# Two DeepNorm layers on one core: closing norm and output by column halves, first tile in quarters, lists straight from the counts

## What was changed

- The closing norm writes x in four pieces (row block by column half) instead of two, and each piece is transposed, split and multiplied, or stored, on its own.
- In layer 0 the first half of the first weight tile arrives as two quarters, the first ahead of the second row block of x; VectorE rounds the first quarter, ScalarE the second. Eight matmuls on zeros run before the first transpose.
- The first load of tables moves from behind tile 0 to behind tile 2.
- A one-element activation loads Exp or Sigmoid ahead of the wait for its data.
- The counts carry an offset of -512 for a row's own expert, so that the first lists compare the counts directly; the product that made positions is left out, and a copy of the counts follows after the lists.

```diff
@@ -33,6 +33,8 @@
 SLOTS = 32
+MARK = 512
+assert MARK >= 2 * SEQ
 QUAD = P // SLOTS
@@ -128,6 +130,7 @@
     counting = np.concatenate([i[:, None] < i[None, :], np.ones((P, P))], axis=1).astype(f)
+    counting[i, i] = -MARK
     put("counting", (counting.view(np.uint32) >> 16).astype(np.uint16).view(f))
@@ -137,7 +140,7 @@
     put("iota", np.arange(SLOTS))
-    put("place", np.arange(SLOTS) + 1)
+    put("place", np.arange(SLOTS) - MARK)
     put("passes", np.arange(SEQ // SLOTS) * SLOTS)
...
@@ -458,8 +462,10 @@
-            for t in range(TT):
+            def load_row(t):
                 sp.dma_start(x[:, t, :], x_in[0, t * P:(t + 1) * P, :]).then_inc(row_in[t], 16)
+
+            load_row(0)
             for l in range(DEPTH):
@@ -474,18 +480,24 @@
                     if i == 0:
-                        half = KC // 2
-                        sp.dma_start(slot(0, w)[:, 0:half, :], src[:, 0:half, :]
-                                     ).then_inc(start_half_in, 16)
+                        half, quarter = KC // 2, KC // 4
+                        if l == 0:
+                            sp.dma_start(slot(0, w)[:, 0:quarter, :], src[:, 0:quarter, :]
+                                         ).then_inc(start_in[0], 16)
+                            sp.dma_start(slot(0, w)[:, quarter:half, :], src[:, quarter:half, :]
+                                         ).then_inc(start_in[1], 16)
+                            load_row(1)
+                        else:
+                            sp.dma_start(slot(0, w)[:, 0:half, :], src[:, 0:half, :]
+                                         ).then_inc(start_in[0], 16)
                         sp.dma_start(slot(0, w)[:, half:, :], src[:, half:, :]
                                      ).then_inc(tile_in[0], 16)
-                        if l == 0:
-                            load_table(TAB["ident"])
                     else:
                         sp.dma_start(slot(i % RAW, w), src).then_inc(tile_in[i % RAW], 16)
-                    if i == 2 and l > 0:
-                        used(2, 3, 4, 5)
-                        load_table(MIXER_TAB)
+                    if i == 2:
+                        if l > 0:
+                            used(2, 3, 4, 5)
+                        load_table(MIXER_TAB if l > 0 else TAB["ident"])
@@ -542,9 +554,10 @@
             for t in range(TT):
-                sp.wait_ge(x_ready, 1).then_inc(x_ready, -1)
-                sp.dma_start(out[0, t * P:(t + 1) * P, :], x[:, t, :]).then_inc(out_in, 16)
-            sp.wait_ge(out_in, 16 * TT)
+                for c in (slice(0, NB), slice(NB, 2 * NB)):
+                    sp.wait_ge(x_ready, 1).then_inc(x_ready, -1)
+                    sp.dma_start(out[0, t * P:(t + 1) * P, c], x[:, t, c]).then_inc(out_in, 16)
+            sp.wait_ge(out_in, 16 * 2 * TT)
@@ -599,10 +612,10 @@
-            def stay_warm(times, bank=bank_y[0]):
+            def stay_warm(times, bank=bank_y[0], of=ident):
                 for _ in range(times):
-                    nc.tensor.matmul(bank[:, 0:P], ident, ident, start=True, stop=True)
+                    nc.tensor.matmul(bank[:, 0:P], of, of, start=True, stop=True)
@@ -618,18 +631,23 @@
                 if l == 0:
+                    pe.wait_ge(zeroed, 1)
+                    stay_warm(8, of=tmp[:, 0, 0:P])
                     pe.wait_ge(ident_in, 16)
                     pe.wait_ge(row_in[0], 16)
-                    turn_row("XT0", x, 0)
+                    turn_half("XT0", 0, 0)
+                    turn_half("XT0", 0, 1)
+                    pe.wait_ge(x_high_ready[l], 1)
+                    pe.wait_ge(start_first, 1)
+                    sweep(0, range(0, KC // 4), x_high, wh, start=True)
+                    pe.wait_ge(start_high[l], 1)
+                    sweep(0, range(KC // 4, KC // 2), x_high, wh)
                     pe.wait_ge(row_in[1], 16)
-                    turn_row("XT1", x, 1)
-                    stay_warm(11)
-                    pe.wait_ge(x_high_ready[l], 1)
-                    pe.wait_ge(start_high[l], 1)
-                    sweep(0, lower, x_high, wh, start=True)
+                    turn_half("XT1", 1, 0)
+                    turn_half("XT1", 1, 1)
                     copied("XT0", "Prv0")
                     sweep(0, lower, x_low, wh)
-                    pe.wait_ge(x_high_ready[l], 2)
+                    pe.wait_ge(x_high_ready[l], 3)
                     sweep(1, lower, x_high, wh, start=True)
@@ -638,19 +656,27 @@
                 else:
-                    stay_warm(24)
+                    stay_warm(19)
                     pe.wait_ge(x_ready, 1).then_inc(x_ready, -1)
-                    turn_row("XT0", x, 0)
-                    stay_warm(5)
+                    turn_half("XT0", 0, 0)
+                    stay_warm(3)
+                    pe.wait_ge(x_ready, 1).then_inc(x_ready, -1)
+                    turn_half("XT0", 0, 1)
                     pe.wait_ge(x_high_ready[l], 1)
                     pe.wait_ge(start_high[l], 2)
-                    sweep(0, range(KC), x_high, wh, start=True)
+                    sweep(0, lower, x_high, wh, start=True)
                     pe.wait_ge(x_ready, 1).then_inc(x_ready, -1)
-                    turn_row("XT1", x, 1)
+                    turn_half("XT1", 1, 0)
+                    pe.wait_ge(x_high_ready[l], 2)
+                    sweep(0, upper, x_high, wh)
+                    pe.wait_ge(x_ready, 1).then_inc(x_ready, -1)
+                    turn_half("XT1", 1, 1)
+                    pe.wait_ge(x_high_ready[l], 3)
+                    sweep(1, lower, x_high, wh, start=True)
+                    pe.wait_ge(x_high_ready[l], 4)
+                    sweep(1, upper, x_high, wh)
                     copied("XT0", "Prv0")
                     sweep(0, range(KC), x_low, wh)
-                    pe.wait_ge(x_high_ready[l], 2)
-                    sweep(1, range(KC), x_high, wh, start=True)
                     copied("XT1", "Prv0")
@@ -839,11 +865,12 @@
-            def turn_row(name, src, t):
-
-                v = begin(name).rearrange("p b c -> p (b c)")
-                for k in range(KC):
-                    mm = nc.tensor.transpose(v[:, k * P:(k + 1) * P], src[:, t, k * P:(k + 1) * P],
+            def turn_half(name, t, c):
+
+                out = (banks if c else begin)(name)[:, c, :]
+                for k in range(KC // 2):
+                    j = c * KC // 2 + k
+                    mm = nc.tensor.transpose(out[:, k * P:(k + 1) * P], x[:, t, j * P:(j + 1) * P],
                                              ident)
@@ -1177,15 +1204,23 @@
-                src = take(f"XT{t}").rearrange("p b (a s) -> p (b a) s", s=P)
-                nc.scalar.activation(x_high[:, :, t * P:(t + 1) * P], src, ACT.Copy
-                                     ).then_inc(x_high_ready[l], 1)
+                for c in range(2):
+                    src = take(f"XT{t}")[:, c, :].rearrange("p (a s) -> p a s", s=P)
+                    nc.scalar.activation(x_high[:, c * KC // 2:(c + 1) * KC // 2, t * P:(t + 1) * P],
+                                         src, ACT.Copy).then_inc(x_high_ready[l], 1)
...
-                landed = tile_in[0] if b else start_half_in
+                landed = tile_in[0] if b else start_in[0]
                 act.wait_ge(landed, 16).then_inc(landed, -16)
                 nc.scalar.activation(half_tile(high, 0, NB, b), half_tile(ring, 0, NB, b), ACT.Copy
+                                     ).then_inc(start_high[l], 1)
+
+            def split_second_quarter(l):
+
+                c = slice(TILE // 4, TILE // 2)
+                act.wait_ge(start_in[1], 16)
+                nc.scalar.activation(high[:, 0, c], ring[:, 0, c], ACT.Copy
                                      ).then_inc(start_high[l], 1)
@@ -1209,7 +1244,12 @@
+            def load_function(f):
+
+                nc.scalar.activation(e4[:, 1, 0:1], e4[:, 0, 0:1], f)
+
             def exps(i):
+                load_function(ACT.Exp)
                 act.wait_ge(max_ready, 1).then_inc(max_ready, -1)
@@ -1227,6 +1267,7 @@
             def silu_gate(n):
+                load_function(ACT.Sigmoid)
                 ps = take(f"Prg{n}")
@@ -1312,22 +1353,20 @@
             act.wait_ge(warm, 1)
-            nc.scalar.activation(nmx[:, 1:2], nmx[:, 0:1], ACT.Copy)
+            nc.scalar.activation(e4[:, 0, :], nmx[:, :], ACT.Copy)
             for l in range(DEPTH):
...
                     split_x(0, l)
-                    split_start(0, l)
+                    split_second_quarter(l)
                     split_x(1, l)
                     split_start(1, l)
-                    split_high(1)
                 else:
...
                     split_x(0, l)
-                    split_high(1, (0,))
                     split_x(1, l)
-                    split_high(1, (1,))
+                split_high(1)
                 act.dma_start(rb[:, :], b_route[bass.ds(l, 1)].broadcast_to((P, RW))
@@ -1541,14 +1580,15 @@
```

(63 more changed lines are left out.)

## The program it belongs to

```python
h = layer_norm(ALPHA * x + hybrid_mixer(x, w_in, w_ret_o, w_dsa_o, w_out), ln1_g, ln1_b)
x = layer_norm(ALPHA * h + hierarchical_moe(h, ...), ln2_g, ln2_b)

# hybrid_mixer: proj = x @ w_in, split by columns into retention (4 heads), sparse attention
#   (8 heads, the 64 best keys of each row) and two sigmoid gates
merged = sigmoid(gr) * (ret @ w_ret_o) + sigmoid(ga) * (att @ w_dsa_o)
return merged @ w_out

# hierarchical_moe: best of 4 groups, then the best 2 of its 8 experts for each row
y[row] = sum(gate * ((silu(x_row @ w_gate[e]) * (x_row @ w_up[e])) @ w_down[e]))
```

## The kernel as it stood

| what | before |
|---|---|
| median of 3 runs (lowest, highest) | 1621.63 us (1621.56, 1623.05) |
| the profiled execution: its time, its span | 1617.59 us, 1615.8 us |
| TensorE busy, VectorE busy, ScalarE busy | 1301.0, 620.2, 385.0 us |
| memory traffic | 524.59 MB, 325 GB/s over the span |
| stretch 0 to 24 us: granted clock, DMA | 1.00, 331 GB/s |
| stretch 370 to 800 us (experts): granted clock, DMA | 0.82, 426 GB/s |
| one store of x rows (512 KB), issue to landing | 2.6 us |

### One profiled run, no edit

One profiled execution on the slowest core, in us unless ns is written; L12 is line 12 of the kernel. 1 busy time (PEld: TensorE's weight loads), 2 busy tenths in 40 slices (PEclk: granted clock), 3 DMA queues, 4 the chain that ended last, 5 costly groups with the idle time before them and its releaser, 6 DMA issues. The chain is left out here.

```text
span 1615.8 us, 21337 instructions
## 1 busy us (share of the span) xinstructions
PE 1301.0 (81%) x8698; PEld 888.2 (55%) x8698; DVE 620.2 (38%) x1055; ACT 385.0 (24%) x429; POOL 0.2 (0%) x4
## 2 busy tenths in 40 slices
PE   8999999999756656657799999999997556556656
PEld 7998789996312212212298987899953122212212
DVE  5788576555100100100177875865641001000102
ACT  4334644322100000001143346343220001000000
POOL 0000000000000000000000000000000000000000
PEclk9999999999978877878899999999998778788878
DMA  8455445689999999999954454366999999999996
GB/s 300 158 187 193 167 157 201 242 339 414 426 423 428 428 428 426 428 427 428 406 194 173 157 208 147 141 236 239 363 427 426 423 427 428 428 428 426 428 426 254
DMA packets 95382, 524.59 MB, mean 325 GB/s; under 512 B 5312, under 2 KB 9792, under 8 KB 65616
## 3 DMA queue, kind: packets, MB, share of 16 engines
q1 hardware_dynamic: 94560, 523.10, 80.3%
q10 hardware_dynamic: 752, 0.50, 0.1%
HBM read 522.53 MB, written 1.05 MB: 324 GB/s over the span
## 5 line engine op out<-in xcount | busy, mean ns | idle before, releaser
L995 PE MATMUL psum<-ring,aqT 128*32 128x512 f32 x1536 | 279.7, 706 | 115.5 <-PEq L983 115.5
L1625 DVE TENSOR_TENSOR w_low<-ring,w_high 128x2048 fp32r<-128x2048 f32 (+2 forms) x108 | 239.8, 2261 | 69.7 <-DVEq L1624 68.3
L1201 ACT ACTIVATE w_high<-ring 128x2048 fp32r<-128x2048 f32 (+2 forms) x108 | 198.8, 1887 | 196.8 <-ACTq L1197 179.3
L995 PE MATMUL psum<-spare,aqT 128*32 128x512 f32 x256 | 134.7, 717 | 100.4 <-PEq L1050 100.4
L1859 DVE TENSOR_TENSOR qk<-psum,qk 128x512 f32<-128x512 f32 x16 | 11.1, 692 | 482.4 <-DVEq L1858 482.4
L995 PEld LDWEIGHTS psum<-ring,aqT 128*32 128x32 f32 x1536 | 76.2, 128 | 214.3 <-issue 214.2
L995 PE MATMUL psum<-rv,tmp 128*32 128x512 f32 x240 | 123.5, 705 | 67.3 <-PEq L1077 67.3
L675 PE MATMUL psum<-x_high,w_high 128*128 128x256 f32 x512 | 146.8, 287 | 0.0
L675 PE MATMUL psum<-x_high,w_low 128*128 128x256 f32 x512 | 143.3, 280 | 0.0
L675 PE MATMUL psum<-x_low,w_high 128*128 128x256 f32 x512 | 143.2, 280 | 0.0
L595 PE MATMUL psum<-w_high,x_high 128*128 128x512 f32 (+2 forms) x352 | 137.8, 392 | 4.5 <-PEq L575 4.5
(11 more groups left out here) (254 smaller groups left out, 2280.6 us busy)
## 6 DMA issues: line engine op xcount, KB each, us to landing
ring<-in_w_gate_dram SPq DMA_DIRECT2D x56, 2048.0 KB, 33.3
ring<-in_w_in_dram SPq DMA_DIRECT2D x34, 2048.0 KB, 7.9
ring<-in_w_up_dram SPq DMA_DIRECT2D x28, 2048.0 KB, 22.2
spare<-in_w_up_dram SPq DMA_DIRECT2D x14, 2048.0 KB, 14.1
rv<-in_w_down_dram SPq DMA_DIRECT2D x12, 2048.0 KB, 30.8
rg<-in_w_down_dram SPq DMA_DIRECT2D x12, 2048.0 KB, 35.1
x_xT<-in_w_down_dram SPq DMA_DIRECT2D x12, 2048.0 KB, 39.5
ring<-in_w_down_dram SPq DMA_DIRECT2D x12, 2048.0 KB, 29.1
```

Source lines behind the costliest of these rows:

```text
L995: mm = nc.tensor.matmul(bank[s, :], lhs[:, c, s], w[:, k, n * NB:(n + 1) * NB], start=(c == 0), stop=(c == chunks - 1))
L1201: nc.scalar.activation(half_tile(high, i % HIGH, w, b), half_tile(ring, i % RAW, w, b), ACT.Copy).then_inc(high_ready, 1)
L1625: V.tensor_tensor(half_tile(low, i % RAW, w, b), half_tile(ring, i % RAW, w, b), half_tile(high, i % HIGH, w, b).bitcast(f32), ALU.subtrac ...
```

## A guess before measuring

The prediction took TensorE to bound the kernel outside the expert stages, which run at the memory's rate. Its gains, 3.0 + 1.7 + 0.4 + 0.3 = 5.4 us, gave 1616.2 us, range 1613.5 to 1619.5.

## On the chip

Faster: a run takes 0.65% less time than it did.

The changed kernel takes 1609.51 us (median of 5 runs, 1608.04 to 1611.73) against 1621.56 us before (5 runs, 1619.09 to 1623.05). The ratio is 0.9935 with a 95% interval of 0.9924 to 0.9947, so about 10.5 us less, between 8.6 and 12.3; the two medians lie 12.05 us apart, inside that interval. The profiled execution took 1608.99 us against 1617.59, its span is 1607.2 us against 1615.8: the two traces account for 8.6 us. The forecast was 5.4 us, and its lowest time, 1613.5, was still too high.

A forecast was written before the change was run, and what follows sets the result against it.

The forecast's parts named there:

- The step that failed: Exp and Sigmoid table loads on ScalarE: said to be off TensorE's path, so moving them gains nothing.
- Its own first sentence: Outside the expert stages TensorE bounds the kernel, with 2.3 us of waiting between 20 us and 372 us.
- The start: Layer 0's first tiles: TensorE begins near 6.8 instead of 10.9, tile 0 ends near 20.2; gain 3.0 us.
- The boundary between the layers: Between the layers VectorE sets the end; earlier transposes and x_low outweigh a norm about 0.5 us longer; gain 1.7 us.
- The forecast's other term: Between the layers, writing x in halves lets the first transposes start 1.4 us earlier.
- The lists: In both layers the 0.19 us list product and its wait drop out, 0.25 us each; counted as 0.4 us.
- The end: After the last product, halving the 512 KB store saves 0.6 us, the longer norm gives back 0.3; gain 0.3 us.
- The way to slower: Pauses between quarters drop TensorE's clock to 1.2 GHz, costing 11 us on 48 matmuls: 1627 us; chance of slower 0.05.

## Afterwards

### Why the prediction was wrong: a wait it counted but did not look into

Tile 0 and tile 1 are the first two weight tiles of a mixer; the router's first sum ends the mixer's share of a layer.

**Main cause.** The time fell by 10.5 us (8.6 to 12.3), and about 5 us of it come from four one-element Sigmoid activations per layer, ahead of the wait for the sigmoid's data; three of the four find another table loaded, and the 1.28 us load of the Sigmoid table then falls into the wait. With this edit alone in the kernel before, the time was 1614.37 us against 1619.18 (6.6 us less, interval 4.2 to 9.1), and the two mixers, from tile 1 to the router's first sum, took 327.16 and 327.38 us instead of 329.52 and 329.79. The changed kernel without the loads ahead gained 5.5 us instead of 10.5, and four waits of TensorE of 0.92 to 0.94 us were back.

**The step that failed.** The prediction said that function loads are off TensorE's path and bring nothing; they brought about 5 us. Its own first sentence had the evidence against it: TensorE waits 2.3 us in layer 0's mixer. Only 0.50 us of that was the wait at tile 1. The other two, of 0.93 us, came where TensorE needed the PSUM banks (in which its sums land) of the gated tile before; these were held by the chain of table load (1.28 us), sigmoid (1.02 us) and VectorE's product (1.23 us). Layer 1 had two more, of 1.23 and 0.93 us. The busy share hid them: from 150 to 220 us TensorE was busy for 68.15 of 70 us. Each round lost more than the wait shows: 15.60 against 14.43 us from one sigmoid to the next, 1.17 us, with 0.93 us of it listed as a wait.

The Trainium skill, page "ScalarE: Activation LUTs", section "What ACT_TABLE_LOAD costs", gives about 1283 ns for a load and adds about 1380 ns of drain. The load is 1.28 us in every row here, and the sigmoid before the change started at 170.54, 0.01 us after its load ended. No drain is seen there, where ScalarE had been idle, nor at the Exp load at 177.86, which began 0.02 us after an activation and was followed by the first Exp at 179.15; so here the measured load of 1.28 us is the price.

**What the loads ahead do not do.** They save no load: in the attention part ScalarE alternates between Exp and Sigmoid, with 11 loads in both kernels. The two groups of loads before, and the one after (busy time, mean ns, then idle time before them):

```profile
L1232 ACT ACT_TABLE_LOAD x6 | 7.7, 1283 | 22.0 <-ACTq L1231 22.0
...
L1217 ACT ACT_TABLE_LOAD x5 | 6.4, 1283 | 0.1
```

```profile
L1249 ACT ACT_TABLE_LOAD x11 | 14.1, 1283 | 0.2
```

Idle time of 22.0 us stood ahead of the six Sigmoid loads: ScalarE had the time to load, and spent it waiting. The Exp loads had no idle time ahead of them before, and little is left for moving them: the Sigmoid edit alone gives 4.77 of the mixers' 4.98 us.

**The start: mechanism right, size nearly.** The forecast was that quarters let TensorE begin sooner and that tables behind tile 2 let tile 1 land sooner. Forecast 3.0 us, measured 2.56. Tile 1 starts at 20.68; forecast near 20.2. The forecast took both as one effect, and the runs bear that out: with the tables back behind tile 0, tile 1 started at 23.36 behind a wait of 2.20 us, and with later tables alone at 22.54.

**The boundary between the layers: size near, engine wrong.** Forecast 1.7 us, measured 1.35. The forecast had VectorE set the end, with tile 1's low part. TensorE's timelines, before and after:

```profile
812.23 2.13 PE L615 MATMUL psum<-w_high,x_high 128*128 128x512 f32 x8
...
824.34 0.37 PE L595 MATMUL psum<-w_high,x_high 128*128 128x448 f32 x1
```

```profile
806.37 1.17 PE L628 MATMUL psum<-w_high,x_high 128*128 128x512 f32 x4
...
818.78 0.37 PE L608 MATMUL psum<-w_high,x_high 128*128 128x448 f32 x1
```

From its first matmul on weights to tile 1 no wait of TensorE is listed in either trace. VectorE's low part came 1.87 us sooner (13.02 instead of 14.89 us behind the norm's first product), and TensorE did not wait for it. That first matmul came 3.51 us behind the norm's first product instead of 5.16, 1.65 us sooner, and tile 0 gave 0.30 us back (12.41 against 12.11 us). The forecast's other term, transposes 1.4 us earlier, was the one that counted: they began 1.06 us sooner (804.70 - 802.86 = 1.84 us instead of 809.97 - 807.07 = 2.90). That 1.7 us was near is in part luck. The norm's products grew by 0.76 us (at the end of the kernel from 5.03 to 5.79 us, first product to end of the last), more than the 0.5 us put down. This edit was not run alone.

**The lists: right.** The forecast was that the product for positions and its wait drop out twice, 0.4 us. In layer 0 the router gave 0.23 us, in layer 1 0.58 us; 0.36 us of the latter lie before the list is made and stay unexplained, so the lists gave about 0.45 us. This edit was not run alone either.

**The end: wrong sign, small.** Forecast a gain of 0.3 us: 0.6 from a smaller last store, 0.3 given back by the longer norm. A store of 256 KB lands in 2.0 us instead of 2.6, and the tail after the last product is 2.48 instead of 3.11 us, the 0.6 forecast; but the norm's products are 0.76 us longer, not 0.3: 0.13 us lost. The forecast priced the same longer norm at 0.5 us between the layers and at 0.3 here; it was too small in both.

**The sum.** In the two traces, start, boundary, routers and end gave 2.56 + 1.35 + 0.81 - 0.13 = 4.59 us against the 5.4 forecast; the missing term is the 4.98 us of the mixers; the expert stages gave back 0.97 us. Router and expert stage of layer 0 (router's first sum to first closing statistics) took 448.1 to 449.9 us in the six profiled kernels, so 1 us there lies within their spread. The 1.9 us between the traces' 8.6 and the timed 10.5 stay open.

**The way to slower.** The fear was that TensorE would pause for quarters and its clock would fall. The granted clock of the first 24 us stayed 1.00 in the changed kernel, where its pauses after the first matmul were 0.83 us at most. With the tables back behind tile 0 a pause of 2.20 us was followed by 4 us at a granted clock of 0.59.

### What to carry to other kernels

List every wait of the engine that bounds a stage, however short, and follow each back to its start before calling anything off the path: four waits of about 1 us were half of this gain. Where ScalarE changes functions and waits for data in between, a one-element activation of the next function ahead of the wait hides the load, if the idle time ahead of the load is longer than the load itself (here 3.1 to 4.9 us against 1.28). Two edits that feed the same meeting point (data landed, engine free) are costed together: here later tables alone moved tile 1 by 0.70 us, the rest of the start alone by nothing, and both together by 2.56.

### What the runs showed that was not expected

- One pause cost twice. With the tables back behind tile 0, TensorE waited 2.20 us, the granted clock over the next 4 us was 0.59 (mostly 1.2 instead of 2.4 GHz), and the mixer took 1.6 us longer than without the pause. In the kernel before, the clock was still 1.00 after the pause of 0.50 us at the same place. Only one trace has the long pause, so that it was the pause that lowered the clock is likely and not shown by itself. The Trainium skill, page "TensorE: Matmul & The Clock Gate", section "Part 1: The HAM clock gate", names these two levels and ties them to how busy the engine has been; these rows agree.
- A wait of 0.93 us on the profile cost 1.17 us per round. The row counts it from the modelled end of the eight matmuls before it (186.49 + 1.48 = 187.97). Without a wait the next tile starts ahead of that end: in the changed kernel at 183.79, with the end at 182.66 + 1.48 = 184.14. From the start of these eight to the second matmul of the next tile it is 189.20 - 186.49 = 2.71 us before and 184.21 - 182.66 = 1.55 us after, 1.16 us apart.
